# FFN norms and closing norms: the inverse root taken on a row copied over all partitions, 256 columns wide, instead of on a column of tokens

**Profile.** The page is one execution under the profiler, slowest core; times in us unless marked ns, Lnnn a source line. Parts: engine busy times, 40 slices in busy tenths (PEclk is TensorE's granted clock), DMA queues, the critical chain, the costliest instruction groups (busy, mean ns, idle before and its releaser), DMA issues.

```text
span 2007.9 us, 26189 instructions
## 1 busy us (share of the span) xinstructions
PE 1932.2 (96%) x10948; PEld 1659.7 (83%) x10948; DVE 1348.5 (67%) x1493; ACT 978.1 (49%) x1228; POOL 159.6 (8%) x157
## 2 busy tenths in 40 slices
PE   8999999999999999989999999989998999989997
PEld 6888877888888888778888888878887888878886
DVE  6876676677677776657776555568765654568764
ACT  5444564544444446545444565445443655445442
POOL 0000512100000005111000110000000110000000
PEclk9999999999999999999999999999999999999998
DMA  6555522354555455223554443444544344434542
GB/s 259 207 179 181 191 97 93 120 194 179 192 189 186 174 186 185 105 84 141 180 188 174 156 165 129 167 166 160 188 178 171 129 149 146 168 147 168 188 174 79
DMA packets 47637, 326.78 MB, mean 163 GB/s; under 512 B 5536, under 2 KB 5536, under 8 KB 12192
## 3 DMA queue, kind: packets, MB, share of 16 engines
q1 hardware_dynamic: 46656, 322.73, 44.9%
q10 hardware_dynamic: 864, 2.39, 0.3%
HBM read 324.05 MB, written 1.05 MB: 162 GB/s over the span
## 4 chain that ended last, share of the span: by engine, by line
PE 82%; issue 9%; DVE 4%; ACT 2%; POOL 1%; DMA 1%; SPq 0%; ACTq 0%; POOLq 0%; DVEq 0%
PE ps L486 29%; PE ps L487 15%; PE ps L480 8%; PE ps L482 8%; PE ps L481 8%; PE ps L631 2%; PE ps L633 2%; PE ps L632 2%; PE ps L676 1%; PE ps L643 1%; POOL stat L2019 1%; ACT w_hi L291 1%; PE ps L665 1%; PE ps L648 1%; DMA raw<-in_parts 1%
## 5 line engine op out<-in xcount | busy, mean ns | idle before, releaser
L291 ACT CAST w_hi<-raw 128x2048 fp32r<-128x2048 f32 (+5 forms) x315 | 582.6, 1851 | 632.2 <-PE ps L487 420.5
L298 DVE TENSOR_TENSOR w_lo<-raw,w_hi 128x2048 fp32r<-128x2048 f32 (+5 forms) x315 | 700.1, 2224 | 268.1 <-ACT w_hi L291 265.1
L486 PE MATMUL ps<-x_hl,w_hi 128*128 128x512 f32 x2112 | 752.8, 401 | 11.9 <-DVE x_hl L1473 7.6
L487 PE MATMUL ps<-x_hl,w_lo 128*128 128x256 f32 x2112 | 594.9, 282 | 0.0
L486 PEld LDWEIGHTS ps<-x_hl,w_hi 128*128 128x128 f32 x2112 | 399.2, 189 | 112.7 <-issue 8.1
L487 PEld LDWEIGHTS ps<-x_hl,w_lo 128*128 128x128 f32 x2112 | 401.3, 190 | 0.0
L486 PE MATMUL ps<-hid_hl,w_hi 128*128 128x512 f32 x1056 | 371.0, 393 | 0.0
L487 PE MATMUL ps<-hid_hl,w_lo 128*128 128x256 f32 x1056 | 298.7, 283 | 0.0
L480 PE MATMUL ps<-w_hi,x_hl 128*128 128x512 f32 (+3 forms) x672 | 265.0, 394 | 3.8 <-DVE x_hl L1473 3.8
L482 PE MATMUL ps<-w_hi,x_hl 128*128 128x512 f32 (+3 forms) x672 | 256.2, 381 | 0.0
L481 PE MATMUL ps<-w_lo,x_hl 128*128 128x512 f32 (+3 forms) x672 | 255.7, 380 | 0.0
(11 more groups left out here) (249 smaller groups left out, 1923.6 us busy)
## 6 DMA issues: line engine op xcount, KB each, us to landing
raw<-in_parts SPq DMA_DIRECT2D x275, 1024.0 KB, 4.8
raw<-in_parts SPq DMA_DIRECT2D x24, 768.0 KB, 4.2
raw<-in_parts SPq DMA_DIRECT2D x4, 928.0 KB, 4.5
raw<-in_parts SPq DMA_DIRECT2D x4, 864.0 KB, 4.3
raw<-in_parts SPq DMA_DIRECT2D x6, 512.0 KB, 3.7
raw<-in_parts SPq DMA_DIRECT2D x4, 576.0 KB, 3.7
const<-in_const ACTq DMA_DIRECT2D x1, 1098.0 KB, 6.1
h<-in_x_t SPq DMA_DIRECT2D x2, 512.0 KB, 6.2
```

The source lines that it names most:

```text
L291: nc.scalar.copy(w_hi[:, i % RING, 0:n_of(i)], raw[:, i % RING, 0:n_of(i)]).then_inc(high_ready, 1)
L298: nc.vector.tensor_tensor(w_lo[:, s, 0:n], raw[:, s, 0:n], w_hi[:, s, 0:n].bitcast(F32), ALU.subtract).then_inc(low_ready, 1)
L486: nc.tensor.matmul(ps[:, bank, :], w_h, hl.rearrange("p x n -> p (x n)"), start=start, stop=False, skip_group_check=True)
L487: return nc.tensor.matmul(ps[:, bank, 0:SEQ], w_l, hl[:, 0, :], start=False, stop=stop, skip_group_check=True)
```

**Starting point.**

- median of 3 runs: 1999.81 us (1996.63 to 2005.62)
- profiled execution: its own time, its span: 2010.33 us, 2007.9 us
- busy: TensorE / VectorE / ScalarE / GpSimd: 96% / 67% / 49% / 8%
- granted TensorE clock, share of full speed, over the span: 0.981
- granted clock just after a closing norm (1556 to 1560, 1560 to 1562, 1562 to 1564 us): 0.50, 0.86, 1.00
- TensorE's longest total of waits: for GpSimd's power, ahead of the matmuls that bring the factor back to a row: 14.1 us in 9 waits

**Reference program.**

```python
def rms_norm(x, g):
    xf = x.astype(jnp.float32)
    y = xf * lax.rsqrt(jnp.mean(xf * xf, axis=-1, keepdims=True) + RMS_EPS)
    return (y * g.astype(jnp.float32)).astype(x.dtype)

def first_block(...):
    for l in range(DEPTH):                                 # DEPTH = 2
        h = h + 0.5 * swiglu(rms_norm(h, ffn1_norm[l]), ...)
        h = h + hybrid_mixer(rms_norm(h, mix_norm[l]), ...)
        h = h + 0.5 * swiglu(rms_norm(h, ffn2_norm[l]), ...)

def hybrid_layer(...):                                     # second block, twice
    h = rms_norm_2(x, n_pre_mix)
...
    x = x + rms_norm_2(merged @ w_o, n_post_mix)           # closing norm of a mixer
    h = rms_norm_2(x, n_pre_ffn)
    gu = h @ w_ffn_gu
    ffn = (jax.nn.silu(gu[..., :D_FF_2]) * gu[..., D_FF_2:]) @ w_ffn_down
    return x + rms_norm_2(ffn, n_post_ffn)                 # closing norm of an FFN
```

**Change tried.** The six FFN norms and four closing norms no longer go over a token column. One TensorE matmul with a matrix of ones on the left gives the sum of squares as a row of 256 on all 128 partitions at once. VectorE scales it from PSUM into `row_b`, and GpSimd raises `row_b` to the power -1/2 in place, 128x256 instead of 128x2; the two matmuls back to rows and the copy are gone. Where an FFN has a closing norm, VectorE also keeps a row `eps_row` that its closing norm needs. In a closing norm the `split_lo` that stood behind the scaling is now ahead of it. The norms at the head of the mixers stay as they were.

```diff
@@ -501,12 +502,10 @@
                                          stop=True, skip_group_check=True)
                 m.then_inc(sum_done, 1)
 
-            def to_rows(bank, col):
-
-                for t in range(TT):
-                    m = nc.tensor.matmul(ps[:, bank, SEQ + t * P:SEQ + (t + 1) * P], col[:, t:t + 1].to_broadcast([P, P]), ident,
-                                         start=True, stop=True, skip_group_check=True)
-                m.then_inc(bcast_done, 1)
+            def stats_rows(bank):
+
+                pe.wait_ge(acc_ready, due("acc_ready"))
+                nc.tensor.matmul(ps[:, bank, SEQ:2 * SEQ], cst("ones"), acc, start=True, stop=True, skip_group_check=True).then_inc(sum_done, 1)
 
             def ffn(i0, post_norm):
                 x0 = due("xlo_ready", KC) - KC
@@ -528,7 +527,7 @@
                     for c, f in order:
                         if p == stats_at and (c, f) == (0, 1):
                             pe.wait_ge(const_in, 16)
-                            stats_sum(STATS_FFN)
+                            stats_rows(STATS_FFN)
                         if i == 0 and (c, f) == (KC // 2, 0):
                             part_ready(0)
                         if p == 0 and f == 0:
@@ -536,9 +535,6 @@
                         m = matmul_pair(pair_banks(p) + f, hi[:, c, f * P:(f + 1) * P], lo[:, c, f * P:(f + 1) * P],
                                         x_hl[:, c, :, :], c == 0, c == KC - 1)
                     m.then_inc(part_used, 1)
-                    if p == stats_at:
-                        pe.wait_ge(root_ready, due("root_ready"))
-                        to_rows(STATS_FFN, rstd)
                 for q in range(KC // 2):
                     if q == 1:
                         pe.wait_ge(up_free, u0 + 2 * STEPS)
@@ -556,9 +552,7 @@
                                 m.then_inc(chunk_done, 1)
                         m.then_inc(part_used, 1)
                 if post_norm:
-                    stats_sum(STATS_FFN)
-                    pe.wait_ge(root_ready, due("root_ready"))
-                    to_rows(STATS_FFN, post)
+                    stats_rows(STATS_FFN)
 
             def turn(ready, n, src, o=0, bank=0):
                 for t in range(TT):
@@ -1011,9 +1005,7 @@
                 project_out(k, WO2, 1, x=merged_x)
                 project_out(k, WO2, 2, 11, x=merged_x)
                 project_out(k, WO2, 3, read=(gained_ready, KC * POSTS_BEFORE[s]), x=merged_x)
-                stats_sum(STATS_MIX)
-                pe.wait_ge(root_ready, due("root_ready"))
-                to_rows(STATS_MIX, post)
+                stats_rows(STATS_MIX)
 
             def warm_up(n):
 
@@ -1486,26 +1478,31 @@
             def token_roots(bank):
 
                 dve.wait_ge(sum_done, due("sum_done"))
-                step(nc.vector.tensor_scalar(eps_ms, ps[:, bank, 0:TT], EPS / D, EPS * EPS, ALU.mult, ALU.add))
                 nc.vector.tensor_scalar(rstd, ps[:, bank, 0:TT], 1 / D, EPS, ALU.mult, ALU.add).then_inc(mean_ready, 1)
 
-            def row_factor(bank):
-                dve.wait_ge(bcast_done, due("bcast_done"))
-                step(nc.vector.tensor_copy(row_b, ps[:, bank, SEQ:2 * SEQ]))
+            def row_roots(bank, closes):
+
+                dve.wait_ge(sum_done, due("sum_done"))
+                nc.vector.tensor_scalar(row_b, ps[:, bank, SEQ:2 * SEQ], 1 / D, EPS, ALU.mult, ALU.add).then_inc(mean_ready, 1)
+                if closes:
+                    nc.vector.tensor_scalar(eps_row[:, :], ps[:, bank, SEQ:2 * SEQ], EPS / D, EPS * EPS, ALU.mult, ALU.add).then_inc(dve_step, 1)
+                    chain[0] += 1
 
             def post_norm(s, bank, scaled, part, added=0):
 
 
                 for c in range(added, KC):
+                    if c == 5:
+                        split_lo(dve, part)
                     add_square(c)
                 dve.wait_ge(sum_done, due("sum_done"))
+                sums = ps[:, bank, SEQ:2 * SEQ]
                 if scaled:
-                    nc.vector.scalar_tensor_tensor(post, ps[:, bank, 0:TT], 1 / D, eps_ms, ALU.mult, ALU.add).then_inc(mean_ready, 1)
+                    dve.wait_ge(dve_step, chain[0])
+                    nc.vector.scalar_tensor_tensor(row_b, sums, 1 / D, eps_row[:, :], ALU.mult, ALU.add).then_inc(mean_ready, 1)
                 else:
-                    nc.vector.tensor_scalar(post, ps[:, bank, 0:TT], 1 / D, EPS, ALU.mult, ALU.add).then_inc(mean_ready, 1)
-                due("root_ready")
-                split_lo(dve, part)
-                row_factor(bank)
+                    nc.vector.tensor_scalar(row_b, sums, 1 / D, EPS, ALU.mult, ALU.add).then_inc(mean_ready, 1)
+                dve.wait_ge(root_ready, due("root_ready"))
                 last = s + 1 == len(STAGES)
                 for q in range(KC // 2):
                     pair = gained[:, 2 * q:2 * q + 2, :]
@@ -1566,12 +1563,12 @@
                     both(u_tmp, 1)
                     for c in range(KC):
                         add_square(c)
-                token_roots(STATS_FFN)
-                due("root_ready")
+                row_roots(STATS_FFN, post_norm_)
+                root = due("root_ready")
                 if s:
                     split_lo(dve, i0 + 3)
                     both(u_tmp, 1)
-                row_factor(STATS_FFN)
+                dve.wait_ge(root_ready, root)
                 scaled_gate(0)
                 split_lo(dve, i0 + 4)
                 hidden(0)
@@ -1589,7 +1586,7 @@
 
                 for q in range(KC // 2):
                     split_lo(dve, i0 + 2 * STEPS + 3 * q + 3)
-                    if q < KC // 2 - 1:
+                    if q < KC // 2 - 1 or post_norm_:
                         split_lo(dve, i0 + 2 * STEPS + 3 * q + 4)
                     for c in (2 * q, 2 * q + 1):
                         b = down_bank(c)
@@ -2030,7 +2027,7 @@
             nc.gpsimd.memset(unsel[:, :, :], 0.0).then_inc(pad_set, 1)
             pool.wait_ge(const_in, 16)
             for s, (tag, l, i0) in enumerate(STAGES):
-                token_roots(rstd)
+                token_roots(rstd if tag in MIXERS else row_b)
                 if s and STAGES[s - 1][0] in ("mix", "mix2"):
                     pool.wait_ge(hidlo_ready, STEPS * FFN_BEFORE[s] + 3)
                     pool.sem_clear(range(mixer_sems[0].num, mixer_sems[-1].num + 1))
@@ -2084,7 +2081,7 @@
                     nc.gpsimd.memset(pool_pad[:, :], 0.0).then_inc(S["rope_ready"], 1)
                     group_roots(mdue, group_rs[:, 4:12])
                 if tag in ("mix2", "ff2"):
-                    token_roots(post)
+                    token_roots(row_b)
 
 
 def lay_out(inputs):
```

More of the change, by code:

```diff
@@ L230, in build @@
         small2 = sb("small2", [P, SMALL2_W])
+        eps_row = sb("eps_row", [P, SEQ])
         ps = ctx.enter_context(nc.psum_tensor("ps", [P, 8, 512], F32))
@@ L257, in build @@
         sq_ready, acc_ready, sum_done, mean_ready = sem("sq_ready"), sem("acc_ready"), sem("sum_done"), sem("mean_ready")
-        root_ready, bcast_done = sem("root_ready"), sem("bcast_done")
+        root_ready = sem("root_ready")
         gained_ready, sets_clear = sem("gained_ready"), sem("sets_clear")
@@ L378, in build @@
         pool_scale, gla_gain, mla_gain = small2[:, 1024:1028], small2[:, 1028:1032], small2[:, 1032:1037]
-        eps_ms, rstd, post = stat[:, 2:4], stat[:, 4:6], stat[:, 6:8]
+        rstd = stat[:, 4:6]
         group_ss, group_rs = stat[:, 8:44], stat[:, 44:80]
```

**Estimate beforehand.** TensorE is busy for 96% of the span, so whatever stops it at the norms adds to the time. The terms 1999.8 + 151 + 198 + 10 gave 2359 us; it predicted 2356 us, range 2315 to 2395.

**After the run.** Slower: a run takes 18.3% more time than it did.

The kernel after takes 2368.59 us (2367.77 to 2369.53, 4 runs) against 2001.11 us before (4 runs): a ratio of 1.1833, 95% interval 1.1811 to 1.1856. It is slower by 367 us.

A forecast was written before the change was run, and what follows sets the result against it.

The forecast's parts named there:

- The price of the wide power: GpSimd's power at 256 columns: 158 ns a column and 0.38 us fixed, so 40.8 us.
- the prediction's rival case: GpSimd pipelines wide powers at a few ns a column, under 2 us each; about 1987 us; faster by over 0.5%: 0.09.
- The closing norms: Four closing norms, nothing running beside them: 42.5 us against 5.3 us, the last 3.4 us before; 151 us more in all.
- The FFN norms: Six FFN norms: TensorE runs out of parts while the power runs and stalls 33 us each, 198 us in all.
- how long TensorE can work on after the power starts: FFN norms: power starts near 573.3, TensorE has parts to run until about 588.
- The end of the stall: FFN norms: power ends near 616; the next low half, 5.5 us after the gate's scaling, is ready near 622.
- The slow clock: After each FFN stall TensorE's clock is at half speed some 4 us: about 2 us lost each, 10 us in all.

**Why the prediction was right, with one term undersized.**

The main cause of the measured outcome, 2368.59 us instead of 2001.11 us: GpSimd's power costs 159 ns for each column, and the change makes it 256 columns wide where it was 2. With 2 of the 256 columns powered in all ten norms the kernel took 1980.63 us, with 128 it took 2168.28 us, with all 256 it takes 2368.59 us.

- **The price of the wide power.** The prediction went from 697, 1647 and 2904 ns for 2, 8 and 16 columns in the trace before, a straight line of 158 ns a column, to 40.8 us for 256. Measured were 20.72 us for 128 columns and 41.12 us for 256. The line holds over sixteen times the width that the trace before had shown. The Trainium skill, page GPSIMD Engine Reference, section Elementwise — side-by-side cycle accounting, measures about 2.6 cycles per element for a two-input add, at 1.2 GHz; by that figure 256 columns would be an estimated 0.6 us. In the trace after, plain two-input operations of GpSimd on 128x256 take somewhat more, 0.74 to 1.25 us, and the power on the same shape takes more than thirty times as long as they do. A power worked off in a pipeline, with 1987 us for the kernel, was the prediction's rival case, and it fell.
- **The closing norms.** Forecast were 42.5 us each instead of 5.3 us, 151 us in all. Measured from the sum to the end of the power: 42.4 us. With the full width put back in the closing norms alone the time rose by 166 us from 1980.63 us; less the 11.5 us that the shorter path saves there (three times 3.4 us and 1.4 us), that is 154 us net.
- **The FFN norms.** Forecast were stalls of 33 us, 198 us in all. Measured were stalls of 34.7 to 37.4 us, 214 us in all. This is the undersized term, and the step behind it is how long TensorE can work on after the power starts. The prediction gave it parts for 14.7 us; it had them for 12.9 us in the FFN that the prediction was read from, and for 9.3 to 13.3 us over the six. The end of the stall was right: the next low half came 5.6 us after the power's end, where 5.5 us after the gate's scaling were forecast.
- **The slow clock.** Forecast were about 2 us of work lost behind each stall, put down as 10 us in all. Measured were 13 us, as the granted clock in the first 5 us behind the six stalls was 0.50 to 0.72. Stalls and slow clock make 227 us. With 2 columns in the FFN norms and 256 in the closing norms the kernel took 2146.75 us, 222 us less than the kernel after; the 5 us between are not explained, and one side of that difference is a single run, out of a set in which the kernel before took 3 us more than beside the kernel after.
- **Runway, not duration, sets the price in an FFN.** In the third FFN, 12.9 us of runway (the time for which TensorE still has parts) less 5.6 us of following work leave 7.3 us of a power hidden. 43.1 - 7.3 = 35.8 us is the stall measured with 256 columns. The same 7.3 us give 22.7 - 7.3 = 15.4 us for 128 columns, as measured, and almost nothing for 32 columns, a power of 7.4 us, with which the kernel stayed within 3 us of the one with 2.
- **What the change gained.** The path without the two matmuls, the copy and the split beside the power is worth 24 us: 2004.45 us before against 1980.63 us with 2 columns. The prediction set only the part of it in the closing norms against the loss. Of the 24 us, 12 are read from the closing norms and 8 from the FFN norms, where two matmuls and TensorE's wait for the narrow power are gone. Some 4 us go with slightly quicker gate and up matmuls, whose cause was not settled.
- **The sum.** The terms as the traces show them: 2001 us before, less the 24 us gained, plus 162 us for four closing norms' powers that are 40.4 us longer each, 214 us of stalls in the FFNs and 13 us of slow clock make 2366 us, against 2368.59 us for the whole. The prediction's terms added up to 2359 us, and it gave 2356 us without saying where the 3 us went. Its FFN terms were 19 us too small and it left out 12 us of gain. That these two partly cancel is luck; the mechanism and the price of a column are not.

**What to carry to other kernels.**

Before an operation is widened, look for the same operation at two or three widths in the trace: a straight line through them gives an estimate for the new width, and here it held from 16 to 256 columns. The time of a plain add or product of GpSimd was no guide to its power here. A step off the main engine costs only what goes beyond the work that this engine still has in hand, less the steps that have to follow; in the closing norms nothing is in hand, and all of it was paid.

**What the runs showed of the hardware.**

Who starts first decides what VectorE's split and GpSimd's power do to each other. In one FFN norm of the kernel after the split began 0.16 us ahead of the power, and the power took 43.09 us. In another the power began 0.17 us ahead; it took 41.12 us, and the split 2.59 us instead of 2.28 us:

```profile
1544.47 0.41 DVE L1488 TENSOR_SCALAR eps_row<-ps 128x256 f32<-128x256 f32 x1
...
1544.63 41.12 POOL L2016 TENSOR_TENSOR arena<-arena,const 128x256 f32<-128x256 f32 x1 [16.09 <-DVE arena L1486]
...
1544.80 2.59 DVE L299 TENSOR_TENSOR w_lo<-raw,w_hi 128x2048 fp32r<-128x2048 f32 x1
```

The 2 us are the same at 128 columns (22.70 against 20.72 us) and at 2 (2.67 against 0.70 us), and they are about what is left of the split when the power starts; so it looks as if a power that comes second first waits for the split. The first line shows that not every instruction of VectorE does this: the scaling into `eps_row`, which reads PSUM, also began 0.16 us ahead of a power, and did not delay it. The split grows the longer the power beside it: 2.28 us with 2 or 32 columns, 2.38 us with 128, 2.59 us with 256. The Trainium skill, page GPSIMD Engine Reference, section Specifications, has GpSimd's way to SBUF shared with VectorE, with contention from VectorE instructions with two SBUF inputs, as the split has; the traces agree.
